# When the two last weight units ahead of layer 0's experts are loaded, and where the gates and the count are computed

**Profile.** How to read it: one execution, slowest core, us unless ns; L and a number is a source line. 1 busy time by engine, 2 the same in 40 slices (tenths; PEclk the granted TensorE clock), 3 DMA queues, 4 the chain that set the end, 5 groups by cost and what they waited for, 6 DMA issues and landing times.

```text
span 1192.8 us, 15046 instructions
## 1 busy us (share of the span) xinstructions
PE 989.5 (83%) x6294; PEld 649.9 (54%) x6294; DVE 407.2 (34%) x741; ACT 291.9 (24%) x454; POOL 130.1 (11%) x154
## 2 busy tenths in 40 slices
PE   4799999889939988678717999999999788877775
PEld 2587776444437554344305878787877664333321
DVE  2743133652550202020167453333352542221114
ACT  4521223440110202020144364343442211000101
POOL 2401113300011112000001111110220000000000
PEclk9799999999968999999968999999999788887978
DMA  9946778993188999999982433333264989999992
GB/s 338 329 119 244 267 274 304 407 382 148 44 332 306 352 418 420 419 422 420 389 294 66 146 106 106 106 106 106 106 204 152 423 345 420 421 421 421 421 421 110
DMA packets 87261, 335.13 MB, mean 281 GB/s; under 512 B 9821, under 2 KB 34905, under 8 KB 61209
## 3 DMA queue, kind: packets, MB, share of 16 engines
q1 hardware_dynamic: 77736, 312.77, 66.9%
q0 software_dynamic: 9456, 21.39, 5.5%
HBM read 329.76 MB, written 12.75 MB: 287 GB/s over the span
## 4 chain that ended last, share of the span: by engine, by line
PE 57%; DMA 30%; DVE 6%; SPq 3%; issue 2%; ACT 1%; POOL 0%; DVEq 0%; POOLq 0%; ACTq 0%
PE bank L1411 40%; DMA ring<-in_moe_w_dram 27%; PE bank L1860 5%; PE bank L1440 3%; PE bank L1417 3%; PE bank L1891 3%; DMA ring<-in_ada_w_dram 1%; PE bank L1783 1%; SPq L655 1%; PE bank L1576 1%; SPq L701 1%; DMA arena<-h_d,gidx 1%; DMA y_d<-arena,sidx 0%; DMA arena<-y_d 0%; ACT hT L1185 0%
## 5 line engine op out<-in xcount | busy, mean ns | idle before, releaser
L1860 PE MATMUL bank<-ring,arena 128*64 128x256 f32 (+1 forms) x1920 | 191.3, 429 | 66.6 <-DMA ring<-in_moe_w_dram 65.1
L1860 PEld LDWEIGHTS bank<-ring,arena 128*64 128x64 f32 (+1 forms) x1920 | 102.2, 133 | 156.1 <-DMA ring<-in_moe_w_dram 106.1
L1411 PE MATMUL bank<-ring_parts,hT_parts 128*128 128x512 f32 x352 | 128.9, 396 | 2.5 <-DVE arena_parts L2638 2.5
L1411 PE MATMUL bank<-hT_parts,ring_parts 128*128 128x512 f32 (+1 forms) x288 | 106.1, 369 | 0.0
L2130 DVE TENSOR_TENSOR ring_parts<-ring,ring_parts 128x2048 fp32r<-128x2048 f32 x38 | 85.7, 2290 | 51.2 <-ACT ring_parts L1104 51.1
L1891 PE MATMUL bank<-ring,arena 128*64 128x512 f32 (+1 forms) x448 | 85.8, 611 | 16.6 <-DMA ring<-in_moe_w_dram 15.3
L1104 ACT ACTIVATE ring_parts<-ring 128x2048 fp32r<-128x2048 f32 x44 | 82.2, 1906 | 57.6 <-DMA ring<-in_w_in_e_dram 44.8
L1411 PE MATMUL bank<-ring_parts,arena_parts 128*128 128x512 f32 x288 | 94.4, 391 | 0.0
L2500 DVE TENSOR_TENSOR arena<-bank,arena 128x512 f32<-128x512 f32 x12 | 8.2, 691 | 248.1 <-PE bank L1860 209.2
L1411 PE MATMUL bank<-bc_gate_parts,ring_parts 128*128 128x512 f32 (+1 forms) x288 | 89.0, 377 | 3.2 <-DVE hT_parts L2154 2.5
L1411 PE MATMUL bank<-arena_parts,ring_parts 128*128 128x512 f32 (+1 forms) x288 | 85.8, 365 | 0.0
(11 more groups left out here) (243 smaller groups left out, 1142.6 us busy)
## 6 DMA issues: line engine op xcount, KB each, us to landing
ring<-in_moe_w_dram SPq DMA_DIRECT2D x180, 1024.0 KB, 26.0
ring<-in_ada_w_dram SPq DMA_DIRECT2D x48, 1024.0 KB, 16.1
ring<-in_w_in_o_dram SPq DMA_DIRECT2D x24, 1024.0 KB, 7.8
ring<-in_w_in_e_dram SPq DMA_DIRECT2D x12, 1024.0 KB, 15.3
ring<-in_w_out_o_dram SPq DMA_DIRECT2D x8, 1024.0 KB, 5.9
arena<-in_moe_w_dram SPq DMA_DIRECT2D x5, 1024.0 KB, 16.8
ring<-in_w_out_e_dram SPq DMA_DIRECT2D x4, 1024.0 KB, 20.1
arena<-mod_rows_d POOLq DMA_DIRECT2D x4, 1024.0 KB, 8.8
```

What stands on the lines that cost most here:

```text
L1411: ins = pe.matmul(where, stationary, moving, start=(start and i == 0), stop=(last and i == len(pairs) - 1))
L1860: ins = pe.matmul(bank(n)[S * i:S * (i + 1), c:c + HIDDEN], A(A_XGT + p * D + k * P + S * i, S), moe_unit(layer, m0 + 2 * k + w)[:, HIDDEN ...
```

**Old kernel.**

| | before |
|---|---|
| time, median of 3 runs | 1191.1 us (1188.8 to 1191.76) |
| profiled execution, its time / span | 1194.8 us / 1192.8 us |
| granted TensorE clock, mean | 0.927 |
| TensorE busy | 989.5 us (83%) |
| VectorE / ScalarE / GpSimd busy | 407.2 / 291.9 / 130.1 us |
| moved by DMA | 335.13 MB, mean 281 GB/s |
| chain that ended last | TensorE 57%, DMA 30%, VectorE 6% |

**Task.**

```python
def hier_moe(h, gw, gb, ew, eb, w1, w3, w2):
    gp = jax.nn.softmax(h @ gw + gb, axis=-1)
    g_val, g_idx = lax.top_k(gp, 1)
    g_onehot = jax.nn.one_hot(g_idx[..., 0], N_GROUPS)
    el = (h @ ew + eb).reshape(B, L, N_GROUPS, EXPERTS_PER_GROUP)
    ep = jax.nn.softmax(jnp.sum(el * g_onehot[..., None], axis=-2), axis=-1)
    e_val, e_idx = lax.top_k(ep, 2)
    e_w = e_val / jnp.sum(e_val, axis=-1, keepdims=True) * g_val
    ...
    for gi in range(N_GROUPS):          # w1, w3: 1024 x 2048, w2: 2048 x 1024 per group
        hid = jax.nn.silu(h @ w1[gi]) * (h @ w3[gi])
        hid = hid.reshape(B, L, EXPERTS_PER_GROUP, EXPERT_HIDDEN) * gates[:, :, gi, :, None]
        out = out + hid.reshape(B, L, GROUP_HIDDEN) @ w2[gi]
    return out
```

**Modification.** Three edits, all in layer 0. SyncE issues units 14 and 15 only when the four first gathers have landed. VectorE computes the gates (five small instructions) after it has made the indices, no longer ahead of the ranks. The copy of the fullest expert's count to an integer stands ahead of the wait for the table, and the indices are signalled by the instruction that writes them; that signal came with the copy of the count before. Layer 1 keeps its order.

```diff
@@ moe_stream (SyncE) @@
                     done(sp, job("table", 0))
                     sp.wait_ge(s_addr, 1)
+                    for p in range(PACKS[0]):
+                        sp.wait_ge(s_gath[p], 16)
                     to_place(14)
                     to_place(15)
@@ route (VectorE) @@
+                def gate_values():
+
+                    dve.wait_ge(s_rexp, 2 * layer + 2)
+                    step(dve.tensor_reduce(sumg, eg, AX_X, ALU.add))
+                    step(ts(den, t2, 1.0, None, ALU.add))
+                    step(tt(den, den, sumg, ALU.mult))
+                    step(dve.reciprocal(gates[:, 0, 0:nt], den))
+                    step(tt(gates[:, 1, 0:nt], gates[:, 0, 0:nt], t2, ALU.mult))
+
...
-                dve.wait_ge(s_rexp, 2 * layer + 2)
-                step(dve.tensor_reduce(sumg, eg, AX_X, ALU.add))
-                step(ts(den, t2, 1.0, None, ALU.add))
-                step(tt(den, den, sumg, ALU.mult))
-                step(dve.reciprocal(gates[:, 0, 0:nt], den))
-                step(tt(gates[:, 1, 0:nt], gates[:, 0, 0:nt], t2, ALU.mult))
-
+                if layer == 1:
+                    gate_values()
                 n = job("ranks", layer)
                 done(dve, n)
...
                 if layer == 0:
+                    step(dve.tensor_copy(fullest[:, :], count))
                     n = job("table", layer)
                     done(dve, n)
                     packs = EXPERTS // PACK[layer]
                     ts(sidx[:, 0:packs], bank(n)[:, 0:packs], float(NO_ID), None, ALU.add).then_inc(free_s[n % BANKS], 1)
                     taken(dve, n)
-                    step(ts(gidx[:, 0:packs], sidx[:, 0:packs], 1, None, ALU.logical_shift_right))
-                dve.tensor_copy(fullest[:, :], count).then_inc(s_idx, 1)
+                    ts(gidx[:, 0:packs], sidx[:, 0:packs], 1, None, ALU.logical_shift_right).then_inc(s_idx, 1)
+                else:
+                    dve.tensor_copy(fullest[:, :], count).then_inc(s_idx, 1)
                 dve.wait_ge(s_idx, layer + 1)
 
+                if layer == 0:
+                    gate_values()
```

**Estimate beforehand.** Bound taken: gathered rows and TensorE until about 417 us, then the weight stream. DMA idle falls from 10.2 us to about 4.5 plus 1 us, 4.7 us less, all reaching the end: 1186.3 us, range 1183.2 to 1189.6.

**Effect.** The kernel now needs 0.55% less time.

| | before | after |
|---|---|---|
| time, median | 1190.07 us (1187.72 to 1192.0, 6 runs) | 1184.54 us (1183.53 to 1185.65, 6 runs) |
| ratio to before | | 0.9945, 95% interval 0.9931 to 0.9959 |
| span of the profiled execution | 1192.8 us | 1183.9 us |
| granted TensorE clock, mean | 0.927 | 0.922 |
| moved by DMA | 335.13 MB | 335.13 MB |

The kernel is faster by 5.5 us by the medians. The two profiled spans differ by more, 8.9 us, but part of that lies ahead of the change. So the traces are laid on each other at a mark that the change doesn't touch: the store of the last normed rows.

A forecast was written before the change was run, and what follows sets the result against it.

The forecast's parts named there:

- The gathers were held up by 2 MB of weights: Layer 0, first four gathers: about 1 MB shared some 420 GB/s with 2 MB of weights; alone they land 4 to 5 us sooner.
- The earlier indices: Layer 0, way to the indices: five gate instructions, 1.0 us, and the 0.2 us copy of the count come off it.
- The products start earlier: Layer 0, first expert products on TensorE: start at about 361 us instead of 367.23.
- Nobody waits for the delayed units: Weight units 14 and 15, layer 0: issued near 358 us, landed near 365, read only near 385.
- The feared side effect: Layer 0 ring: delayed 2 MB push the refill back, DMA idles as before, about 1190 us; chance of within 0.3%: 0.33.
- The sum by idle DMA: Three windows of layer 0 from 351 us: 10.2 us idle before, 4.7 us less after, all reaching the end.
- the stop of the stream where TensorE passes from w1 and w3 to w2: Weight stream at 400 to 417 us: this stop goes, as TensorE frees ring places some 6 us earlier.
- the time up to the refill: DMA before the ring refills, layer 0: about 4.5 us idle while only gathers run, then about 1 us.
- The size: Whole kernel: 4.7 us gain from less idle DMA, to 1186.3 us; faster by over 0.3%: 0.62.

**Why the prediction was right.**

**The main cause is the wait.** With the wait for the four first gathers alone the kernel took 1185.45 us against 1190.89, ratio 0.9955; with the whole change the ratio was 0.9945; with the gates and the count reordered but no wait, which is the earlier indices alone, it was 0.9992 (0.9979 to 1.0006). So 5.4 us come with the wait, of 5.5 us by the medians or 6.5 us by the ratio, and the reordered gates and count bring nothing that can be told without it. Beside the wait they may bring about 1 us: the last products of layer 0 started 247.1 us behind a common mark, the store of the last normed rows, with both and 248.3 us with the wait alone.

**The gathers were held up by 2 MB of weights: right.** The prediction had the four gathers, about 1 MB, land 4 to 5 us sooner without the weights beside them. From the issue of the second gather to the first turn of its rows TensorE's chain waited 8.32 us before and 4.25 us after. Counted from the mark, TensorE turned the first two packs of gathered rows 4.7 and 5.2 us sooner, and 3.5 and 3.8 us sooner with the wait alone. In 8 us that hold most of this wait the queue of the weights moved 2.14 MB and that of the gathers 0.40 MB before; after it was 0.34 and 1.10 MB. The DMA: Bandwidth & Descriptors page of the Trainium skill (Queues, rings and completion order) says that each DMA engine takes turns between the queues that have work, a packet at a time. By that, a gather that shares the engines with a weight unit gets only part of them, and the trace agrees: with the earlier indices alone, where the weights were issued 1.7 us behind the first gather, the first pack reached TensorE at 349.59 us and the second at 356.60.

**The earlier indices: right in size, but of little use.** The prediction took 1.2 us off the way to the indices. The first gather was issued 6.14 us behind the mark instead of 7.27, so 1.1 us sooner. Without the wait the second pack was then turned 16.8 us behind the mark, where it was 17.0.

**The products start earlier: right.** Forecast was from 367.23 to about 361 us; measured, laid on the trace before, 361.9, which is 5.35 us earlier and not quite the 6 us that were forecast.

**Nobody waits for the delayed units: right.** They were to be issued near 358 us, and were at 358.1 on the same scale; the 256 products of w1 and w3 took 27.85 us before and after. The feared side effect, that they push the refill of the ring back, did not come: the refill began at 363.85 us on that scale instead of 369.21.

**The sum by idle DMA: right in its total, wrong in its parts.** The prediction counted, in the 66 us from 351 us on, 10.2 us idle before and 5.5 us after, 4.7 us less, and added that the stop of the stream where TensorE passes from w1 and w3 to w2 would go. That step failed. The stop stayed, 2.1 us idle instead of 3.1, because the stream had moved up along with TensorE. The ring of 12 places for weights was full again, and the next unit went out only when TensorE had read from w2, at 395.12 + 2.83 = 397.95 us instead of 403.31; SyncE's queue waited 14.8 us for it in both. What was mis-sized on the other side is the time up to the refill: 3.0 us idle instead of the 5.5 forecast. Units 14 and 15 ran straight into the refill of the ring, with a DMA share of 1.01 over 17 us, so nothing was idle there where 1 us was forecast. While only gathers ran, 3.0 us were idle and not 4.5; how much of that was filled by the next group's gathers, which were issued as soon as rows were turned, was not worked out. The two errors nearly cancelled, and the idle time fell by 5.1 us.

**The size: a little low.** The forecast gain of 4.7 us compares with 5.5 us by the medians, and that it came so close owes something to luck, as two terms of the sum missed in opposite directions. The last products of layer 0 start 7.1 us earlier in the traces. Idle time is a rough count: over the same 66 us DMA moved 2.5 MB more, which is 6 us at 420 GB/s. The last 1 us up to the end of layer 0, and the 1 us that the profiled span gives back behind it (8.9 us of span less 2.83 us ahead of the change leaves 6.1 us), were not traced to a cause. Single executions differ by as much: the mark came anywhere from 339.80 to 344.15 us in five traces with the same work ahead of it.

**What stays open.** Whether the idle time of the stream or the early start of the products sets the gain was not settled by times. With units 14 and 15 held back a further 7.2 us the products started just as early and DMA idled 1.0 us more. In the trace the last products of layer 0 started 1.0 us later, but the program ended 0.3 us earlier, both counted from the mark. The kernel took 1186.69 us, ratio 0.9958 (0.9943 to 0.9973), which overlaps with the ratio of the whole change.

**What to carry to other kernels.**

When a small transfer that the next stage waits for goes out beside a large one that is needed much later, let the large one wait for the small one's landing: here 2 MB delayed by 6 us held nobody up, as their reader came some 24 us behind the start of the products (14 of the 16 units of w1 and w3 are read first, in 14/16 of 27.85 us), and the time from the second gather's issue to its first use was halved. In a stage that ends with a stream at full rate, add up where the stream idles before and after, over all windows up to the point where it is full in both, and ask of each stop whether it is removed or only moved. Shortening the way to an issue need not help while what it issues still has to share its engines: 1.1 us sooner brought nothing here that could be told.

**What was not expected of the hardware.**

**TensorE's clock rose later where the work ahead of it came in pieces.** After the change the 32 turns ran in one piece of 6.97 us, and the granted clock rose before the products began; with the earlier indices alone the turns came in three pieces with 5.04 and 0.94 us idle between them, and the products themselves ran at half clock at first. Windows of 1 us of the kernel after the change, and then of the one with the earlier indices alone (PEclk is the third number from the end):

```profile
357.00:358.00 1.00, 1.00 (x8) 0.82 (x6) 0.54 (x1) 0.34 (x1) 0.41 (x1) 0.77 0.98 389
358.00:359.00 1.00, 0.07 (x1) 0.00 (x0) 0.69 (x1) 0.26 (x1) 0.69 (x2) 1.00 1.12 459
```

```profile
367.00:368.00 1.00, 1.00 (x6) 0.54 (x5) 0.00 (x0) 0.00 (x0) 0.00 (x0) 0.50 0.16 57
368.00:369.00 1.00, 1.00 (x8) 0.64 (x6) 0.00 (x0) 0.00 (x0) 0.00 (x0) 0.55 0.76 98
369.00:370.00 1.00, 1.00 (x14) 0.69 (x12) 0.00 (x0) 0.00 (x0) 0.00 (x0) 1.00 0.41 131
```

The clock rose from 0.50 (1.2 GHz) to 1.00 (2.4 GHz) over 1 us ahead of the products in the one and nearly 5 us behind their start at 364.16 us in the other. The same 256 products took 27.85 and 30.17 us, so 2.3 us went to the lower clock. The ring was read more slowly for that time too, and DMA idled 12.5 us instead of 10.2 in the 66 us that hold this stage. So in this trace the products started 1.3 us later, went 2.3 us slower, and the last products of layer 0 started 2.0 us later, though the first gather was issued 1.1 us earlier. It is one execution: that the pieces alone kept the clock down was not tested, and the timed runs of this kernel, 1189.11 us against 1190.89, show no loss.
